# Searching the selection threshold two bits a step, with the halo tokens' 63 candidates tested across partitions

## What was changed

The own tokens' search starts with the sign (one count against 0), then takes two bits a step in 15 steps, and then the last bit: 17 steps. In each two-bit step three candidates are tested: VectorE counts the middle one, ScalarE the two others by sign sums, and VectorE adds the three flags into a digit. The halo's 64 copies each test another candidate, six bits at once, in five rounds with one ScalarE pass each; a flag of each partition goes to DRAM and back to all partitions by two transfers that GpSimd issues, and VectorE adds the flags of the same token into a digit. One pass for the sign stands ahead of the rounds and one for the last bit behind them. The parts of the latent attention are put at other steps, one gate product moves into the loop, and both columns' thresholds are now raised, where only the halo's was. Two small tables are loaded in the stage before.

```diff
+    k.search_steps, k.search_sum = p("search_steps", [P, 50], 71, I32), p("search_sum", [P, P], 71.25)
+    tables_in = s("search_tables_in")
     with nc.Block() as block:
+        @block.sync
+        def _(sp):
+            sp.dma_start(k.search_steps[:, :], k.search_step_table).then_inc(tables_in, 16)
+            sp.dma_start(k.search_sum[:, :], k.search_sum_table).then_inc(tables_in, 16)
+            sp.wait_ge(tables_in, 32)
...
+OWN_SHIFTS = tuple(range(29, 0, -2))
+HALO_SHIFTS = (25, 19, 13, 7, 1)
...
-    N, BITS = att.N, 32
-
-    logits_at = [0, 1] + [4 + (13 * n) // 4 for n in range(N - 2)]
-    shares_at = [bit + 1 for bit in logits_at]
-    stored_at = [bit + 2 for bit in logits_at]
+    N, STEPS = att.N, 2 + len(OWN_SHIFTS)
+    LAST = STEPS - 1
+
+    logits_at = [0] + [2 * n - 1 for n in range(1, N)]
+    shares_at = [step + 1 for step in logits_at]
+    stored_at = [step + 2 for step in logits_at]
+    halo_sign_at = {0: 0, 1: 1, 3: 2, 7: 3, 11: 4, 15: 5}
+    sign_number = {}
+    for step in range(STEPS):
+        own = [("own", step, c) for c in (0, 2)] if 0 < step < LAST else []
+        halo = [("halo", halo_sign_at[step])] if step in halo_sign_at else []
+        for key in halo + own if step < 2 else own + halo:
+            sign_number[key] = len(sign_number) + 1
+    sign_number["halo", 6] = len(sign_number) + 1
...
+        @block.gpsimd
+        def _(pool):
+            for n in range(5):
+                pool.wait_ge(halo_flagged, n + 1)
+                pool.dma_start(k.flags_dram.rearrange("(p o) -> p o", o=1), halo_flag).then_inc(flags_out, 16)
+                pool.wait_ge(flags_out, 16 * (n + 1))
+                pool.dma_start(flag_row[:, :], k.flags_dram.partition_broadcast(P)).then_inc(flags_in, 16)
+                pool.wait_ge(flags_in, 16 * (n + 1))
...
-            for bit in range(BITS):
-                act.wait_ge(tried, bit + 1)
-                if bit:
-                    act.wait_ge(signs, bit)
-                nc.scalar.activation(junk_act[:, :], k.isc[:, 1, :], ACT.Sign, scale=-1.0, bias=cand.bitcast(F32)[:, 1:2],
-                                     accum_out=cnt[:, 1:2]).then_inc(signs, 1)
-                if bit in logits_at:
-                    att.softmax_act(act, logits_at.index(bit))
-                if bit - 3 in stored_at[:8]:
-                    gate(stored_at.index(bit - 3))
-                if bit in stored_at:
-                    n = stored_at.index(bit)
+            def own_signs(step):
+                act.wait_ge(tried, step)
+                for c in (0, 2):
+                    act.wait_ge(signs, sign_number["own", step, c] - 1)
+                    nc.scalar.activation(junk_act[:, :], k.isc[:, 0, :], ACT.Sign, scale=-1.0, bias=cand.bitcast(F32)[:, c:c + 1],
+                                         accum_out=below[:, c:c + 1]).then_inc(signs, 1)
+
+            def halo_sign(n):
+                act.wait_ge(halo_tried, n + 1)
+                if n:
+                    act.wait_ge(signs, sign_number["halo", n] - 1)
+                nc.scalar.activation(junk_act[:, :], k.isc[:, 1, :], ACT.Sign, scale=-1.0, bias=halo_cand.bitcast(F32),
+                                     accum_out=halo_below).then_inc(signs, 1)
+
+            for step in range(STEPS + 2):
+                if step in (0, 1):
+                    halo_sign(step)
+                if 0 < step < LAST:
+                    own_signs(step)
+                if step in logits_at:
+                    att.softmax_act(act, logits_at.index(step))
+                if step > 1 and step in halo_sign_at:
+                    halo_sign(halo_sign_at[step])
+                if step in stored_at:
+                    n = stored_at.index(step)
+                    gate(n)
                     att.store_act(act, n, 0)
                     att.store_act(act, n, 1)
                     if n in (4, 8):
                         context(n // 4 - 1)
             context(2)
-            for j in range(8, 12):
+            halo_sign(6)
+            for j in range(9, 12):
...
+            gate(0)
...
-                    gate(n)
+                    gate(n + 1)
...
+            def count(n, threshold):
+                if n >= 2:
+                    dve.wait_ge(counted, n - 1)
+                V.tensor_scalar(junk[:, n % 2, :], k.isc[:, 0, :], threshold, 0.0, ALU.is_lt, ALU.add, accum_out=below[:, 1:2]).then_inc(counted, 1)
+
+            def halo_first():
+                dve.wait_ge(signs, sign_number["halo", 0])
+                halo_done(V.tensor_scalar(halo_took, halo_below, float(T - 2 * TOPK), None, ALU.is_le))
+                halo_done(V.tensor_scalar(best[:, 1:2], halo_took, 1.0, None, ALU.subtract))
+                V.tensor_tensor(halo_cand, best[:, 1:2], halo_table[:, 0:1], ALU.bitwise_xor).then_inc(halo_tried, 1)
+
+            def halo_flags(n):
+                dve.wait_ge(signs, sign_number["halo", n])
+                V.tensor_scalar(halo_flag, halo_below, float(T - 2 * TOPK), None, ALU.is_le).then_inc(halo_flagged, 1)
+
+            def halo_update(n):
+                dve.wait_ge(flags_in, 16 * n)
+                halo_done(V.tensor_tensor_reduce(picked_row[:, :], flag_row[:, :], k.search_sum[:, :], float(1 << HALO_SHIFTS[n - 1]), 0.0,
+                                                 ALU.mult, ALU.add, halo_digit))
+                halo_done(V.tensor_copy(halo_bits, halo_digit))
+                halo_done(V.tensor_tensor(best[:, 1:2], best[:, 1:2], halo_bits, ALU.bitwise_xor))
+                if n < 5:
+                    V.tensor_tensor(halo_cand, best[:, 1:2], halo_table[:, n:n + 1], ALU.bitwise_xor).then_inc(halo_tried, 1)
+                else:
+                    V.tensor_scalar(halo_cand, best[:, 1:2], 1, None, ALU.bitwise_xor).then_inc(halo_tried, 1)
+
+            def halo_last():
+                dve.wait_ge(signs, sign_number["halo", 6])
+                halo_done(V.tensor_scalar(halo_took, halo_below, float(T - 2 * TOPK), None, ALU.is_le))
+                halo_done(V.copy_predicated(best[:, 1:2], halo_took.bitcast(U32), halo_cand))
+
+            def raised(c):
+
+                x, t = k.isc[:, c, :], thr[:, c:c + 1]
+                step_done(V.tensor_scalar(junk[:, 0, :], x, t, 0.0, ALU.is_gt, ALU.add, accum_out=cnt[:, c:c + 1]))
+                step_done(V.tensor_scalar(junk[:, 0, :], x, t, BIG, ALU.is_le, ALU.mult))
+                step_done(V.tensor_tensor_reduce(junk[:, 1, :], junk[:, 0, :], x, 1.0, BIG, ALU.add, ALU.min, least[:, c:c + 1]))
+                step_done(V.tensor_scalar(took, cnt[:, c:c + 1], float(TOPK), None, ALU.is_ge))
+                step_done(V.copy_predicated(best[:, c:c + 1], took.bitcast(U32), least[:, c:c + 1].bitcast(I32)))
+                step_done(V.tensor_scalar(t, t, MASKED / 2, None, ALU.max))
+
+            def ranked(c):
+
+                x, t = k.isc[:, c, :], thr[:, c:c + 1]
+                d.mark(V.tensor_scalar(junk[:, 0, :], x, t, 0.0, ALU.is_gt, ALU.add, accum_out=cnt[:, c:c + 1]))
+                step_done(V.tensor_scalar(Q[:, :], x, t, None, ALU.is_equal))
+                d.mark(V.tensor_scalar(left[:, c:c + 1], cnt[:, c:c + 1], -1.0, float(TOPK), ALU.mult, ALU.add))
+                step_done(V.tensor_tensor_scan(RK[:, :], Q[:, :], Q[:, :], 0.0, ALU.add, ALU.max))
+                step_done(V.scalar_tensor_tensor(out=G[:, c, :], in0=RK[:, :], scalar=left[:, c:c + 1], in1=Q[:, :], op0=ALU.is_gt, op1=ALU.mult))
+                V.scalar_tensor_tensor(out=G[:, c, :], in0=x, scalar=t, in1=G[:, c, :], op0=ALU.is_lt, op1=ALU.add).then_inc(left_out, 1)
+
+            V.memset(halo_cand, 0).then_inc(halo_tried, 1)
+            for c, limit in enumerate((T - 2 * TOPK, T - TOPK, T - 2 * TOPK)):
+                V.memset(limits[:, c:c + 1], float(limit)).then_inc(constants, 1)
+            for n in range(STEPS):
                 if n == 0:
-                    V.memset(cand, 0).then_inc(tried, 1)
+                    count(n, 0.0)
+                elif n < LAST:
+                    dve.wait_ge(tried, n)
+                    count(n, cand.bitcast(F32)[:, 1:2])
+                    if n > 1:
+                        d.mark(V.tensor_tensor(best[:, 0:1], best[:, 0:1], digit_bits, ALU.bitwise_xor))
                 else:
-                    V.tensor_scalar(cand, best, 1 << bit, None, ALU.bitwise_xor).then_inc(tried, 1)
-                dve.wait_ge(tried, n + 1)
-                if cs.n >= 2:
-                    dve.wait_ge(cs.sem, cs.n - 1)
-                cs.mark(V.tensor_scalar(junk[:, n % 2, :], k.isc[:, 0, :], cand.bitcast(F32)[:, 0:1], 0.0, ALU.is_ge, ALU.add,
-                                        accum_out=cnt[:, 0:1]))
+                    dve.wait_ge(tried, n)
+                    count(n, cand.bitcast(F32)[:, 0:1])
                 if n in logits_at:
                     att.logits_dve(dve, logits_at.index(n))
+                if n == 0:
+                    halo_first()
```

(122 more changed lines are left out.)

## What the kernel has to compute

```python
def one_block(args):                      # indexed_sparse_attention
    qb, qib, wib, posb = args
    dots = jnp.einsum('bqhd,bsd->bqhs', qib, ki, preferred_element_type=jnp.float32)
    iscore = jnp.einsum('bqh,bqhs->bqs', wib.astype(jnp.float32), jax.nn.relu(dots))
    causal = pos[:, None, :] <= posb[:, :, None]
    iscore = jnp.where(causal, iscore, -jnp.inf)
    _, idx = lax.top_k(iscore, topk)      # topk = 256 of 1024 keys
    ksel, vsel = k[bidx, idx], v[bidx, idx]
    ...
    p = jax.nn.softmax(sc, axis=-1)
    o = jnp.einsum('bqgrk,bqkgd->bqgrd', p.astype(v.dtype), vsel)
```

## Where the time went without the edit

| what | value |
|---|---|
| median of 3 runs | 1230.76 us (1230.59 to 1243.79) |
| profiled execution, its own time | 1231.61 us |
| its span on the slowest core (core 7) | 1229.9 us |
| spans of the 8 cores | 1215.7 to 1229.9 us |
| busy: TensorE, VectorE, ScalarE, GpSimd | 1061.8, 566.7, 430.9, 91.6 us |
| first candidate of the search | 841.8 us |
| last bit of the search kept | 930.4 us |
| first matmul of the sparse attention | 949.7 us |

### Profiler output for the unedited kernel

One profiled execution on the slowest core, in us unless ns is written; L12 is line 12 of the kernel. 1 busy time (PEld: TensorE's weight loads), 2 busy tenths in 40 slices (PEclk: granted clock), 3 DMA queues, 4 the chain that ended last, 5 costly groups with the idle time before them and its releaser, 6 DMA issues. The chain is left out here.

```text
span 1229.9 us, 16672 instructions; the slowest of 8 cores (1215.7 to 1229.9 us)
## 1 busy us (share of the span) xinstructions
PE 1061.8 (86%) x6585; PEld 868.7 (71%) x6585; DVE 566.7 (46%) x1137; ACT 430.9 (35%) x912; POOL 91.6 (7%) x164
## 2 busy tenths in 40 slices
PE   3689989997999998999799998788985996728997
PEld 1557779986899887955578888644764676728963
DVE  0513347453134835257747654547888422104311
ACT  2512343463422435246422322235772430103310
POOL 2000030000003000020122213000000000001100
PEclk8789999997998998999899999789996987868999
DMA  9800200022110004153021107600221104975971
GB/s 274 277 1 1 69 1 1 1 70 69 31 40 1 1 1 138 35 168 121 24 83 36 37 5 200 175 1 1 69 69 69 70 1 118 288 144 132 288 266 68
DMA packets 90830, 105.74 MB, mean 86 GB/s; under 512 B 31002, under 2 KB 57125, under 8 KB 90625
## 3 DMA queue, kind: packets, MB, share of 16 engines
q1 hardware_dynamic: 62598, 103.05, 26.9%
q10 hardware_dynamic: 28090, 1.61, 1.7%
q0 software_dynamic: 64, 0.02, 0.0%
HBM read 102.97 MB, written 0.64 MB: 84 GB/s over the span
## 5 line engine op out<-in xcount | busy, mean ns | idle before, releaser
L287 PE MATMUL banks<-chunk_hi,h_hi_at 128*128 128x256 f32 (+1 forms) x384 | 118.7, 309 | 3.6 <-DVE chunk_lo L394 2.6
L288 PE MATMUL banks<-chunk_lo,h_hi_at 128*128 128x256 f32 (+1 forms) x384 | 117.0, 305 | 0.0
L289 PE MATMUL banks<-chunk_hi,h_lo 128*128 128x256 f32 (+1 forms) x384 | 116.9, 304 | 0.0
L2704 PE MATMUL banks<-ffn_inT,weights_at 128*128 128x130 f32 x704 | 84.7, 285 | 34.7 <-DVE ffn_conv L2717 27.3
L2704 PEld LDWEIGHTS banks<-ffn_inT,weights_at 128*128 128x128 f32 x704 | 84.4, 201 | 35.0 <-issue 35.0
L287 PE MATMUL banks<-h_hi_at,chunk_hi 128*128 128x512 f32 x224 | 91.5, 409 | 10.6 <-DVE chunk_lo L394 8.5
L288 PE MATMUL banks<-h_lo,chunk_hi 128*128 128x512 f32 x224 | 89.3, 399 | 0.0
L289 PE MATMUL banks<-h_hi_at,chunk_lo 128*128 128x512 f32 x224 | 89.1, 398 | 0.0
L287 PEld LDWEIGHTS banks<-chunk_hi,h_hi_at 128*128 128x128 f32 x384 | 75.1, 196 | 8.3 <-DVE chunk_lo L394 3.0
L288 PEld LDWEIGHTS banks<-chunk_lo,h_hi_at 128*128 128x128 f32 x384 | 75.1, 196 | 2.5
L289 PEld LDWEIGHTS banks<-chunk_hi,h_lo 128*128 128x128 f32 x384 | 75.0, 195 | 2.6
(11 more groups left out here) (467 smaller groups left out, 2151.3 us busy)
## 6 DMA issues: line engine op xcount, KB each, us to landing
weights_at<-in_w_in SPq DMA_DIRECT2D x13, 2048.0 KB, 10.7
weights_at<-in_w_up SPq DMA_DIRECT2D x22, 1024.0 KB, 10.8
ada_weights<-in_w_ada SPq DMA_DIRECT2D x4, 2048.0 KB, 22.6
weights_at<-in_w_out SPq DMA_DIRECT2D x4, 2048.0 KB, 13.8
weights_at<-in_w_down SPq DMA_DIRECT2D x4, 2048.0 KB, 10.0
x_tiles<-in_x SPq DMA_DIRECT2D x4, 1024.0 KB, 20.3
ada_gate_weights<-in_w_ada SPq DMA_DIRECT2D x2, 2048.0 KB, 17.2
x_ring<-in_x SPq DMA_DIRECT2D x8, 512.0 KB, 4.4
```

Source lines behind the costliest of these rows:

```text
L287: nc.tensor.matmul(out, a_hi, b_hi, start=start, stop=False)
L288: nc.tensor.matmul(out, a_hi, b_lo, start=False, stop=False)
L289: return nc.tensor.matmul(out, a_lo, b_hi, start=False, stop=stop)
L2704: ins = nc.tensor.matmul(bank(n), w[:, b, c0:c0 + P], k.hnT[:, b, :], start=(b == 0), stop=(b == KB - 1))
```

## On the chip

The kernel now needs 3.7% more time.

The changed kernel takes 1281.25 us (median of 10 runs, 1276.11 to 1290.63); the kernel before took 1244.75 us in the runs beside it (1227.76 to 1247.42). The ratio is 1.037, with a 95% interval from 1.031 to 1.044: slower.

A forecast was written before the change was run, and what follows sets the result against it. The search loop was taken as close to TensorE's own work, the tail as VectorE's: 9 us less in the loop, 6.5 us given back in the tail, about 2.5 us faster, so 1228 us, range 1219 to 1242 us.

The forecast's parts named there:

- TensorE nearly fills the search loop: Search loop: TensorE busy 74.6 of 88.6 us; none of that work goes away, one gate product of about 2 us added.
- Two two-bit steps: Search loop: about 9 us for two steps and one item of attention, against some 8.5 us of TensorE for the item.
- the first steps: Start of the search loop: some 15 us, waiting for the first scores.
- the loop falls from 88.6 to 79 or 80 us: Search loop: two-bit steps, first steps and the last together should take 79 to 80 us, 9 us less.
- raising the threshold of the own tokens: Behind the loop: a new count, compare and reduction on VectorE, with small steps 4 us, delaying the next stage.
- the last halo updates: Behind the loop, after the raising of the own threshold: 1.5 us.
- A round of flags: Two small transfers in series: 6 us in all; the last round mostly hidden behind the raising, 1 us left over.
- The two rows that the estimate came from: Profile rows of DMA issues before the change: 1.7 us for a 1 KB transfer, 6.7 us for one issued by GpSimd.
- The way to the other side: Rounds of 15 us and more stall VectorE, own search and TensorE: 25 us more, 1256 us; 5% for over 2% slower.

## Afterwards

### Why the prediction was wrong

The forecast was 1228 us, 1219 to 1242; measured were 1281.25 us, 3.7% slower than the kernel before. It had five steps.

1. *TensorE nearly fills the search loop, and none of its work goes away.* This held in part. With the two transfers of each round left out, TensorE was busy 79.58 of 79.70 us on the core where the granted clock was 0.82. But its busy time was no fixed amount: with the flags written in one piece it was 68.67 of 74.60 us at a clock of 0.96, where the loop before had 74.58 us at 0.90.

2. *Two two-bit steps take 9 us and the first steps 15 us, so the loop falls from 88.6 to 79 or 80 us.* The right kind of sum, 5 us too long. With the transfers left out the loop took 74.6 us in the median of the cores. On core 0 the first two steps took 12.2 us there, and the fourteen that follow 8.6 us for two. The two ScalarE passes in series made VectorE wait 11.2 us in all in the changed kernel, and 14.6 us in the kernel with the one-piece write.

3. *Behind the loop, raising the threshold of the own tokens costs 4 us and the last halo updates 1.5 us.* Without the transfers the tail took 23.8 us, against 18.6 before: 5.2 us more, about as forecast.

4. *A round of flags, two small transfers in series, takes 6 us: the four rounds in the loop cost nothing, and the fifth 1 us behind it.* This step failed, and it decided the outcome. A round took 16 to 27 us on the slowest core, and beside the kernel without the transfers the loop was 40.8 us longer (115.4 against 74.6) and the tail 14.5 us (38.3 against 23.8), where the sum had nothing and 1 us. The two rows that the estimate came from, 1.7 us for a 1 KB transfer and 6.7 us for one that GpSimd issues, were of transfers of another shape. The write here is 128 words of 4 bytes from 128 partitions into 128 neighbouring words of DRAM. Its packets ran 1.1 to 1.5 us after the issue in most rounds, and the last signal of their landing came about 7 us after the issue or later (7.2 to 17.3 us until the read was issued). When the same 512 bytes were written in one piece, the read could be issued after 1.8 to 2.0 us in the first two rounds and landed some 3 us later, so that a round took 5 to 6 us, the size that the forecast had; with the 128 pieces 512 or 64 bytes apart the write took 2.0 to 2.2 us as well. Issued from SyncE, the unchanged write still held the read back for 6.8 to 18.8 us. So **the main cause is the write of the flags: 128 pieces of 4 bytes each into neighbouring words of DRAM, which land late.**

5. *The way to the other side: if a round costs 15 us and more, VectorE stands still and holds the rest, 25 us more, 1256 us.* This was the right mechanism, but all that is over 2% slower had been given a chance of 5%, and the size was about half of the real one, 55.4 us in the stage. VectorE, which works in order, stood 54.7 us in front of the five sums of the flags on the slowest core (47 to 62 us on the eight). TensorE lost 41.5 us waiting for stores that ScalarE had behind halo passes, and its clock in the loop fell from 0.90 to 0.76, where it was 0.96 with the one-piece write.

The sum with what was measured: the search and its tail by themselves give 107.1 - 98.4 = 8.7 us back; the transfers as they are cost 153.8 - 98.4 = 55.4 us; together 46.7 us of stage. With transfers that land in 2 us the stage takes 99.5 us, so five rounds with a quick write cost 1.1 us together. That kernel, with the flags 512 bytes apart and a fixed row read back, ran at 1232.22 us, 0.996 of the kernel before (0.990 to 1.003). The forecast of 1228 us was 0.998 of it: the rest of the sum was near, some 5 us too careful in the loop, and the price of one 512-byte write turned its sign.

The Trainium skill bears on this in "DMA: Bandwidth & Descriptors", section "Anatomy of one DMA — SWDGE (gpsimd) path". It puts the fixed cost of a transfer at about 2.0 us, most of it the receipt of the write, and says that the signal's dependence on the write "can cause a surprisingly long delay especially when the write target is HBM". By the first half a round would be about 4 us, an estimate from that page. The one-piece write bears its 2.0 us out (1.8 to 2.0 us, with 3.1 us and more for the read behind it), and the write in pieces does not (7.2 to 17.3 us). The second half agrees with the trace of the write in pieces: packets over at 863.6 us, signals at 870.8 to 875.8 us. The one-piece write goes to the same place and has no such delay, so that the target alone does not explain it.

The Trainium skill also tells, in "SBUF — State Buffer", section "SBUF: two separate sides", of transfers issued by GpSimd that wait for their descriptors while VectorE runs an operation in a two-port mode. The trace speaks against this as the cause here: the write's packets had run by 863.6 us, VectorE was idle for the 12.0 us ahead of 881.53 us, and with SyncE issuing the same transfers the kernel still took 1274.15 us.

What stays open: why the small pieces land so late. In the first round one core of each pair (0 and 1, 2 and 3, 4 and 5, 6 and 7) waited 8 us for its write and the other 13 to 16 us; and where the write took about 8 us the read behind it took 13 to 14 us, so that both cores were done after 18 to 22 us. The 16 signals of such a write came one after the other: on the first core of each pair from 2.3 to 3.8 us after the issue up to 7.6 to 8.1 us, on the second from 7.4 to 9.5 us up to 12.5 to 15.5 us. It looks as if the pieces of two cores were served one behind the other, and reads behind them. No run was made with one core of a pair alone, so this is argued and not shown. With 64 flags in place of 128 the write was little quicker, 6.5 to 6.8 us at best in the first round. Nor was a kernel run that writes its true flags 64 bytes apart and reads them back from there: every quick write here carried a fixed row or was followed by the read of one, so the cost of a quick and correct exchange is not shown.

### What to carry to other kernels

Price a small transfer by the number and the layout of its pieces in DRAM, from a row of the same shape, not by its bytes: one word from each partition into neighbouring words is the costly shape, and the same words in one piece or 64 bytes apart were not. When a round trip stands in the wait of an engine that works in order, multiply its price by the rounds, for it stops that engine and those that it feeds, and TensorE's granted clock was lower with such waits here (0.76 in the loop, 0.96 with the one-piece write). And look in the profile for a cheap instruction with a long idle time in front of it: five sums of 0.3 us pointed to the 54.7 us here.

### What the runs showed of the hardware

- 128 pieces of 4 bytes into 512 neighbouring bytes of DRAM: 7.2 to 17.3 us from the write's issue to that of the transfer that waits for it, although the packets were over after 1.5 us in most rounds. The same bytes in one piece: 1.8 to 2.0 us in the first two rounds of all cores, 5.0 us at most in the later ones. The pieces 64 or 512 bytes apart: 2.0 to 2.2 us, and 5.5 us at most.
- With 64 pieces in place of 128 the write of the first round took 6.5 to 6.8 us on the quicker core of each pair, where it took 7.9 to 8.4 us with 128: less, but far from half.
- A late write slows more than itself. With half of the flags written, the read of quite another row of DRAM landed 10.0 to 12.8 us after its issue in all five rounds of core 1, where it took 3.1 us beside quick writes.
- A loop that lost its waits met the clock as its next bound: without the transfers six cores took 74.6 or 74.7 us for it, and core 2, at 0.82, took 79.7 us with TensorE busy throughout.
